# One-hot coefficient products taken two at a time between eighteen up products

### What does this kernel compute?

```python
def peer(xn, w_q, sub_keys, u, v):
    ...
    top_s, pos = lax.top_k(cand, PEER_TOPK)
    eidx = jnp.take_along_axis(cidx, pos, axis=-1)
    gate = jax.nn.softmax(top_s, axis=-1).astype(xn.dtype)
    ...
        hid = jax.nn.gelu(jnp.einsum('td,thkd->thk', tc, u[ec]), approximate=False)
        return jnp.einsum('thk,thkd->td', gc * hid, v[ec])
```

### Which lines change?

TensorE issues two blocks of coefficients behind every eighteen matmuls of the up products, in place of one behind every nine. The second block of each pair keeps its place among the up products; the first moves nine matmuls later. Nothing is changed on ScalarE, VectorE or in the transfers, and the numbers of matmuls are the same.

```diff
                             if k == K - 1:
                                 mm.then_inc(beside_done, 1)
-                            if q % 3 == 2:
-                                c = q // 3
-                                coefficients(w0 + c, built + c // 4 * 4 + ORDER[c % 4])
+                            if q % 6 == 5:
+                                for c in (q // 3 - 1, q // 3):
+                                    coefficients(w0 + c, built + c // 4 * 4 + ORDER[c % 4])
```

### What does the profiler show before the change?

How to read it: one execution, slowest core, us unless ns; L and a number is a source line. 1 busy time by engine, 2 the same in 40 slices (tenths; PEclk the granted TensorE clock), 3 DMA queues, 4 the chain that set the end, 5 groups by cost and what they waited for, 6 DMA issues and landing times.

```text
span 2525.3 us, 48394 instructions
## 1 busy us (share of the span) xinstructions
PE 2476.3 (98%) x17792; PEld 2274.6 (90%) x17792; DVE 1899.8 (75%) x3685; ACT 1251.5 (50%) x2081; POOL 125.8 (5%) x99
## 2 busy tenths in 40 slices
PE   9999999999999999999999999999999999999999
PEld 8998988999999889998989999999879999778999
DVE  6789997666666888889996666666887757767774
ACT  6754874444444334455864444444344445445443
POOL 0042000000000000061000000000000000000000
PEclk9999999999999999999999999999999999999999
DMA  7445676666655554545776666655545554534555
GB/s 241 143 152 176 195 204 234 212 205 214 208 196 187 189 185 167 168 159 182 202 242 209 210 207 214 208 185 189 189 153 175 173 178 149 114 124 139 179 180 163
DMA packets 192504, 467.22 MB, mean 185 GB/s; under 512 B 81746, under 2 KB 83794, under 8 KB 191456
## 3 DMA queue, kind: packets, MB, share of 16 engines
q1 hardware_dynamic: 118736, 419.99, 50.4%
q0 software_dynamic: 6992, 25.81, 3.7%
q10 hardware_dynamic: 66624, 19.40, 3.2%
HBM read 442.53 MB, written 22.61 MB: 184 GB/s over the span
## 4 chain that ended last, share of the span: by engine, by line
PE 48%; DVE 3%; DMA 1%; ACT 1%; issue 0%; DVEq 0%; ACTq 0%
PE acc L842 14%; PE work L522 9%; PE work L524 9%; PE work L523 9%; PE acc L522 1%; PE acc L523 1%; PE work L856 1%; PE acc L524 1%; DMA ring<-in_gate_in 1%; DVE ring_lo L516 1%; PE work L1071 1%; PE work L1043 0%; DVE arena L2130 0%; PE work L697 0%; PE work L696 0%
## 5 line engine op out<-in xcount | busy, mean ns | idle before, releaser
L516 DVE TENSOR_TENSOR ring_lo<-ring,ring_hi 128x1024 fp32r<-128x1024 f32 x758 | 920.3, 1217 | 440.4 <-ACT ring_hi L510 438.7
L510 ACT ACTIVATE ring_hi<-ring 128x1024 fp32r<-128x1024 f32 (+1 forms) x798 | 832.5, 1051 | 466.3 <-PE acc L842 370.1
L522 PE MATMUL work<-normed_hi,ring_hi 128*128 128x256 f32 (+1 forms) x2512 | 714.2, 284 | 20.4 <-DVE ring_lo L516 13.1
L523 PE MATMUL work<-normed_lo,ring_hi 128*128 128x256 f32 (+1 forms) x2512 | 708.6, 282 | 0.0
L524 PE MATMUL work<-normed_hi,ring_lo 128*128 128x256 f32 (+1 forms) x2512 | 706.5, 281 | 0.0
L842 PE MATMUL acc<-ring_hi,weighed 128*128 128x512 f32 x2048 | 587.9, 396 | 4.8 <-DVE weighed L1951 4.8
L522 PEld LDWEIGHTS work<-normed_hi,ring_hi 128*128 128x128 f32 x2512 | 472.8, 188 | 34.6 <-DVE ring_lo L516 13.7
L523 PEld LDWEIGHTS work<-normed_lo,ring_hi 128*128 128x128 f32 x2512 | 473.7, 189 | 7.9
L524 PEld LDWEIGHTS work<-normed_hi,ring_lo 128*128 128x128 f32 x2512 | 472.1, 188 | 0.0
L842 PEld LDWEIGHTS acc<-ring_hi,weighed 128*128 128x128 f32 x2048 | 373.7, 188 | 83.9 <-DVE weighed L1951 5.2
L522 PE MATMUL work<-arena_parts,ring_hi 128*128 128x256 f32 (+1 forms) x1184 | 337.0, 285 | 3.4 <-DVE arena L2170 1.6
(11 more groups left out here) (289 smaller groups left out, 2499.7 us busy)
## 6 DMA issues: line engine op xcount, KB each, us to landing
ring<-in_u SPq DMA_DIRECT2D x256, 512.0 KB, 3.3
ring<-in_v SPq DMA_DIRECT2D x256, 512.0 KB, 3.3
ring<-in_ffn_in SPq DMA_DIRECT2D x88, 512.0 KB, 3.3
ring<-in_query SPq DMA_DIRECT2D x32, 512.0 KB, 3.3
ficients_of_later_chunks<-gate_b ACTq DMA_DIRECT2D x32, 512.0 KB, 4.6
arena<-ficients_of_later_chunks POOLq DMA_DIRECT2D x32, 512.0 KB, 4.1
ring<-in_ffn_out SPq DMA_DIRECT2D x32, 512.0 KB, 3.8
ring<-in_even_in SPq DMA_DIRECT2D x27, 512.0 KB, 4.3
```

Source lines behind the costliest of these rows:

```text
L510: act.activation(ring_hi[:, n % RING, 0:width], ring[:, n % RING, 0:width], ACT.Copy).then_inc(hi_ready, 1)
L516: eng.tensor_tensor(ring_lo[:, n % RING, 0:width], ring[:, n % RING, 0:width], ring_hi[:, n % RING, 0:width].bitcast(F32), ALU.subtract).t ...
L522: pe.matmul(out, w_hi, hi, start=start, stop=False, **more)
L523: pe.matmul(out, w_hi, lo, start=False, stop=False, **more)
```

### How long did it take before?

| | us |
|---|---|
| Time, median of 3 runs (lowest to highest) | 2527.6 (2525.44 to 2530.93) |
| The profiled execution's own time | 2527.19 |
| Its span in the trace | 2525.3 |
| PE busy over the span | 2476.3 (98%) |
| DVE busy over the span | 1899.8 (75%) |
| ACT busy over the span | 1251.5 (50%) |
| `upcoef` of the first layer, 264 to 370 (106.00): PE / DVE / ACT busy | 103.12 / 104.46 / 89.75 |
| `upcoef` of the second layer, 1190 to 1295 (105.00): PE / DVE / ACT busy | 103.17 / 104.10 / 89.26 |

### What did the forecast say?

A loop through ScalarE and PE was to set the pace, at 7.5 and 7.0 us against 6.5 per group; the excess, 10.5 us a layer, 21 in both with switches counted, gave 2548 us, 2537 to 2557 eight times in ten.

### What happened to the run time?

Change in run time: +0.67%.

The changed kernel takes 2545.16 us (median of 4 runs, 2543.76 to 2546.94) against 2528.49 us (2525.44 to 2530.93) for the kernel before in the same comparison: a ratio of 1.0067, 95% interval 1.0049 to 1.0084, so 16.7 us slower.

What follows compares the result with a forecast made beforehand.

Steps and rivals of the forecast that it cites:

- the sum: Loop from gate rows over b = 0, b = 2, stores and spill to the next gate rows: 7.5 us, against 6.5.
- ScalarE would set the pace: In the two changed stretches, ScalarE becomes what sets the pace, with PE idle before b = 0.
- The length of the loop: From b = 0: 2.65 to b = 2, then 0.68, 0.54, 1.0, 1.19 and 1.43, 7.5 us; every second group 7.0.
- the Gelu on that way: On ScalarE in every second group, a Gelu of 0.5 us stands in the split's place, making the loop 7.0.
- eight gaps of +0.95 and seven of +0.45: Excess of the loop over 6.5 us per group, 10.5 us in a layer, 21 in both.
- the 3.8 us of waits before coefficient blocks: PE's b = 0 starts just after ScalarE's gate rows end; 15 such waits, once for each later group.
- the saved switches: On PE, block-to-up-product switches halve: some 0.1 us each, 64 times over both layers, at most 6 us saved.
- The way to the other side: ScalarE slack hides the later b = 2, fewer switches count, about 2523 us; faster by over 0.2% given 0.08.

### Why was the prediction right?

The main cause of the 16.7 us (2528.49 to 2545.16, ratio 1.0067) is a loop of waits through TensorE and ScalarE. Block b = 0, the second of a group on TensorE, needs the gate rows, a one-hot that ScalarE scales (line 1318). ScalarE comes to the gate rows of the next group only after it has copied b = 2 and b = 3, the third and fourth block, out of PSUM and has issued the group's spill, a DMA. With the pairs, eighteen matmuls of the up products instead of nine stand on TensorE between b = 0 and b = 2. That loop became longer than the 6.5 us that VectorE, which had no idle time before, takes for a group: 7.44 and 6.78 us in turn. Three numbers show it. With the gate rows moved on ScalarE ahead of its wait for b = 2, and all pairs kept, the kernel took 2527.07 us against 2528.75 for the kernel before. With only b = 2 and b = 3 paired it took 2546.51, the whole loss. With only b = 1 and b = 0 paired it took 2526.94, no loss.

- The direction and the mechanism were forecast: the sum was made along the loop, not by busy shares. In sums of busy time the change removes work from TensorE, and by them it could only have been faster or the same. Only the name was loose: the prediction said that ScalarE would set the pace, but ScalarE was busy 76 of 100 us and waited 18.1 us for TensorE's blocks in the first layer. The loop set the pace, not one engine.
- The length of the loop was nearly right. Forecast from rows of before, 7.5 us and, in every second group, 7.0 (7.45 and 6.95 in the sum); measured 7.44 and 6.78. The term that was too large is the Gelu on that way: it was put at 0.5 us, the distance from its start to the next copy before (307.79 to 308.31), and it took 0.27 (305.66 to 305.93 after). The old distance held a part of the wait for b = 2, whose copy started 0.68 us behind the block in both kernels.
- The total was too large. The forecast's eight gaps of +0.95 and seven of +0.45 make 10.75 us in a layer (it wrote 10.5) and 21.5 in both (it wrote 21); measured by the gaps they are 8.1 in a layer, and the medians differ by 16.7. About half of the miss lies in the first two gaps of a layer: the forecast took 6.5 us for each before, but they took 7.78 and 7.08 then and 8.15 and 6.85 after, so that 0.14 us was lost there and not 1.4. The other half lies in the other thirteen, forecast at 9.35 us and measured at 7.98, and is mostly the Gelu. That all fifteen gaps after the change come to 107.7 us, where the forecast makes 108.3, is in part luck: the long first gap made up for the short Gelu.
- One reading of the prediction does not hold in full: it took the 3.8 us of waits before coefficient blocks in the kernel before for waits on the gate rows. With single blocks and the gate rows moved early, 3.5 us of waits are left, and where the profile names a releaser it is now VectorE. The sum did not use them.
- That the saved switches, from the small fp16 matmuls back to the fp32r up products, would bring nothing was forecast and holds: with the gate rows moved early, pairs take 2527.07 and single blocks 2528.03 us, within the scatter of the runs. Behind a block, the first fp32r matmul and the next are 0.20 us apart (302.24 to 302.44 in the trace after), later ones 0.12. By this distance alone a switch costs about 0.08 us, and 64 fewer of them would be some 5 us, an estimate. But VectorE is busy 100.00 of 100 us in both kernels, so what TensorE saves can only become waiting there. The recorded waits show little of it: 3.9 us with pairs against 3.5 with single blocks in the first layer. That a lighter load on VectorE would let the saved time through was not tried.
- The way to the other side was slack on ScalarE that hides the late b = 2. In the order of before there was none to use: ScalarE was busy only 85 of 100 us, but its idle time stood at fixed places (0.52 us beside each spill, 3.5 us in the first layer before Gelus), not where the loop needed it. Another order on ScalarE made the slack usable, as the 2527.07 us show.

### What carries over to other kernels?

When blocks of work move on one engine, follow each block's result round the other engines in their program order until it comes back, and compare that loop with the pace of the fullest engine; a saving in busy time on an engine that does not set the pace is worth nothing, and a loop that grows past the pace costs its excess in each turn. An engine at 85% can be part of such a loop. The cheap remedy is often on the other engine: an operation whose inputs are ready early should stand ahead of the wait, not behind it; here moving one operation of ScalarE, the gate rows, ahead of its wait for b = 2 took 2545 us back to 2527.

### What did the runs show of the hardware that had not been expected?

Nothing in the behaviour of the engines was new. What surprised was the even cancellation. With pairs kept and the gate rows moved early on ScalarE, the gaps between gate rows became uneven (301.93 to 307.89 and on to 314.98, 5.96 and 7.09 us), and still the pair of gaps came to 13.05 us, the same as twice the pace of VectorE before, 13.06 (298.01 to 311.07).

The Trainium skill, "Perfetto Trace Analysis", section "Identifying the Most-Contended Engine", says that matmul busy share is not a good measure of how close TensorE comes to the roofline, while occupancy is a fair one for VectorE. No run here measures the distance to the roofline, but four kernels that took the same time show how little TensorE's share said of it: 98.45 of 100 us before, 97.50 with pairs and gate rows early, 97.58 with single blocks and gate rows early, and 98.80 with only b = 1 and b = 0 paired. Nor is the fall to 97.50 the work of the saved switches, since single blocks fell as far. VectorE's 100.00 stood in every kernel that kept the pace.
